# Expert tiles of 96 places instead of 128 in a two-layer encoder with a grouped mixture of experts

### What does this kernel compute?

```python
def _grouped_moe(x, router_w, router_b, w_gu, w_down):
    t = x.reshape(-1, dm)
    logits = (t @ router_w).astype(F32) + router_b.astype(F32)
    probs = jax.nn.softmax(logits, axis=-1)
    grouped = probs.reshape(-1, N_GROUPS, EXPERTS_PER_GROUP)
    group_score = jnp.sum(lax.top_k(grouped, TOP_K)[0], axis=-1)
    g_sel = jnp.argmax(group_score, axis=-1)
    ...
    top_v, top_i = lax.top_k(jnp.where(in_group, probs, -1.0), TOP_K)
    gates = top_v / jnp.sum(top_v, axis=-1, keepdims=True)
    ...
    for e in range(N_EXPERTS):
        gu = t @ w_gu[e]
        h = jax.nn.silu(gu[:, :D_EXPERT]) * gu[:, D_EXPERT:]
        out = out + combine[:, e:e + 1] * (h @ w_down[e]).astype(F32)

def _trunk(x, ...):
    for i in range(DEPTH):
        ...
        x = _layer_norm(ALPHA * x + mix, ln1_g[i], ln1_b[i])
        ffn = _grouped_moe(x, router_w, router_b, moe_w_gu[i], moe_w_down[i])
        x = _layer_norm(ALPHA * x + ffn, ln2_g[i], ln2_b[i])
```

### Which lines change?

The tile of an expert has 96 places. Gathers and scatters name 96 rows; the transposes read 96 rows and write 96 columns; the rounded copies and remainders of tokens and hidden rows are 96 wide in each of their chunks; the stationary operands of the gate, up and down products have 96 columns, and their results 96 rows. The weights, their splitting and the 512 columns that stream through TensorE in each product are as before. A round of places is 96, so the further path is entered when an expert has 97 tokens or more, and it then makes ROUNDS - 1 = 5 further rounds instead of 3.

```diff
-          y_prompt, y_sample, PLACES=P):
+          y_prompt, y_sample, PLACES=96):
...
-                        ins = pe.transpose(ps[:, c // 4, (c % 4) * P:(c % 4 + 1) * P],
-                                           xg[:, j % 2, c * P:(c + 1) * P], ident[:, :])
+                        ins = pe.transpose(ps[:, c // 4, (c % 4) * PLACES:(c % 4 + 1) * PLACES],
+                                           xg[0:PLACES, j % 2, c * P:(c + 1) * P], ident[0:PLACES, 0:PLACES])
...
-                            ins = products(ps[:, 2 + b, :],
+                            ins = products(ps[0:PLACES, 2 + b, :],
...
-                        ins = pe.transpose(ps[:, 4, k * P:(k + 1) * P], h_tok[:, j % 2, k * P:(k + 1) * P],
-                                           ident[:, :])
+                        ins = pe.transpose(ps[:, 4, k * PLACES:(k + 1) * PLACES],
+                                           h_tok[0:PLACES, j % 2, k * P:(k + 1) * P], ident[0:PLACES, 0:PLACES])
...
-                                ins = pe.matmul(ps[:, 5 + half, :], a[:, k, :], w[:, at], start=first and k == 0,
+                                ins = pe.matmul(ps[0:PLACES, 5 + half, :], a[:, k, 0:PLACES], w[:, at], start=first and k == 0,
...
-                    act.activation(xe_hi[:, j % 2, :, :],
-                                   ps[:, 0:2, :].rearrange("p b (c s) -> p (b c) s", c=4), ACT.Copy
-                                   ).then_inc(s_ghi, 1)
+                    act.activation(xe_hi[:, j % 2, :, :].rearrange("p (b c) s -> p b (c s)", b=2),
+                                   ps[:, 0:2, 0:4 * PLACES], ACT.Copy).then_inc(s_ghi, 1)
...
-                    dve.tensor_tensor(xe_lo[:, j % 2, :, :], ps[:, 0:2, :].rearrange("p b (c s) -> p (b c) s", c=4),
-                                      xe_hi[:, j % 2, :, :].bitcast(F32), ALU.subtract).then_inc(s_glo, 1)
+                    halves = lambda a: a[:, j % 2, :, :].rearrange("p (b c) s -> p b (c s)", b=2)
+                    dve.tensor_tensor(halves(xe_lo), ps[:, 0:2, 0:4 * PLACES], halves(xe_hi).bitcast(F32), ALU.subtract
+                                      ).then_inc(s_glo, 1)
...
-                    pool.indirect_dma_start(out=xg[:, j % 2, :], out_offset=None, in_=source,
-                                            in_offset=bass.IndirectOffsetOnAxis(rows_of[:, e, 0:1], 0),
+                    pool.indirect_dma_start(out=xg[0:PLACES, j % 2, :], out_offset=None, in_=source,
+                                            in_offset=bass.IndirectOffsetOnAxis(rows_of[0:PLACES, e, 0:1], 0),
```

More of the change, by code:

```diff
@@ L179, in trunk @@
         of_flat = lambda a: a[:, :, :].rearrange("p c t -> p (c t)")
-        xe_hi = of_flat(xt_hi)[:, 0:2048].rearrange("p (b c s) -> p b c s", b=2, c=KC)
-        xe_lo = of_flat(xt_lo)[:, 0:2048].rearrange("p (b c s) -> p b c s", b=2, c=KC)
+        xe_hi, xe_lo = (of_flat(a)[:, 0:2 * KC * PLACES].rearrange("p (b c s) -> p b c s", b=2, c=KC)
+                        for a in (xt_hi, xt_lo))
         one_hot = of_flat(xt_hi)[:, 2048:3072].rearrange("p (n s) -> p n s", n=2 * NT)
@@ L598, in place_rows @@
                 for part in parts:
-                    ins = pe.matmul(ps[:, 2 * t + half, :], hot[t], part[:, 2 * half:2 * half + 2, :], start=False,
+                    ins = pe.matmul(ps[:, 2 * t + half, :], hot[t][0:PLACES, :], part[0:PLACES, 2 * half:2 * half + 2, :],
+                                    start=False,
                                     stop=last and part is parts[-1])
@@ L898, in four @@
                             w, x = slice(k * CG, (k + 1) * CG), 4 * kh + k
-                            ins = pe.matmul(ps[:, 2 + e, :], x_of[:, e, x, :], w_of[:, kh, w], start=first and x == 0,
+                            ins = pe.matmul(ps[0:PLACES, 2 + e, :], x_of[:, e, x, :], w_of[:, kh, w], start=first and x == 0,
                                             stop=last and x == KC - 1)
@@ L1281, in gathered_hi @@
                     act.wait_ge(s_gtr, e + (c0 + 1))
-                    act.activation(xe_hi[:, j % 2, :, :],
-                                   ps[:, 0:2, :].rearrange("p b (c s) -> p (b c) s", c=4), ACT.Copy
-                                   ).then_inc(s_ghi, 1)
+                    act.activation(xe_hi[:, j % 2, :, :].rearrange("p (b c) s -> p b (c s)", b=2),
+                                   ps[:, 0:2, 0:4 * PLACES], ACT.Copy).then_inc(s_ghi, 1)
                 def silu(e, j):
                     act.wait_ge(s_hl, e * 2 + (SPLIT0[layer] + 2 + HL_CREDIT))
-                    act.activation(silu_g[:, j % 2, :], ps[:, 2 + j % 2, 0:FE], ACT.Silu).then_inc(s_silu, 1)
+                    act.activation(silu_g[0:PLACES, j % 2, :], ps[0:PLACES, 2 + j % 2, 0:FE], ACT.Silu
+                                   ).then_inc(s_silu, 1)
                 def hidden_read(e, j):
                     act.wait_ge(s_htr, e + (c0 + 1))
-                    act.activation(h_hi[:, :, :].rearrange("p k s -> p (k s)"), ps[:, 4, 0:2 * P], ACT.Copy
-                                   ).then_inc(s_ht, 1)
+                    act.activation(h_hi[:, :, 0:PLACES], ps[:, 4, 0:2 * PLACES].rearrange("p (k s) -> p k s", k=2),
+                                   ACT.Copy).then_inc(s_ht, 1)
                 def down_hi(e, j, turn):
@@ L1314, in result_read @@
                         act.wait_ge(s_sca[j % 2], (e - (j % 2)) * 8 + scattered[j % 2] * layer)
-                    act.activation(ye[:, j % 2, :], ps[:, 5:7, :].rearrange("p b n -> p (b n)"), ACT.Copy,
-                                   scale=gate_slot[:, e:e + 1]).then_inc(s_ye, 1)
+                    act.activation(ye[0:PLACES, j % 2, :], ps[0:PLACES, 5:7, :].rearrange("p b n -> p (b n)"), ACT.Copy,
+                                   scale=gate_slot[0:PLACES, e:e + 1]).then_inc(s_ye, 1)
                 def near_result_hi():
@@ L1320, in near_result_hi @@
                     for half in range(2):
-                        act.activation(near_hi[:, 2 * half:2 * half + 2, :],
-                                       ps[:, 5 + half, :].rearrange("p (c n) -> p c n", c=2), ACT.Copy,
-                                       scale=gate_slot[:, E - 2:E - 1]).then_inc(s_lhi, 1)
+                        act.activation(near_hi[0:PLACES, 2 * half:2 * half + 2, :],
+                                       ps[0:PLACES, 5 + half, :].rearrange("p (c n) -> p c n", c=2), ACT.Copy,
+                                       scale=gate_slot[0:PLACES, E - 2:E - 1]).then_inc(s_lhi, 1)
                 def last_result_hi():
@@ L1327, in last_result_hi @@
                     for half in range(2):
-                        act.activation(last_hi[:, 2 * half:2 * half + 2, :],
-                                       ps[:, 5 + half, :].rearrange("p (c n) -> p c n", c=2), ACT.Copy,
-                                       scale=gate_slot[:, E - 1:E]).then_inc(s_lhi, 1)
+                        act.activation(last_hi[0:PLACES, 2 * half:2 * half + 2, :],
+                                       ps[0:PLACES, 5 + half, :].rearrange("p (c n) -> p c n", c=2), ACT.Copy,
+                                       scale=gate_slot[0:PLACES, E - 1:E]).then_inc(s_lhi, 1)
                 def units(e, j, turn, kh):
@@ L1891, in hidden @@
                         dve.wait_ge(s_htr, e + (c0 - 1))
-                    dve.tensor_tensor(h_tok[:, j % 2, :], ps[:, 2 + j % 2, FE:2 * FE], silu_g[:, j % 2, :], ALU.mult
-                                      ).then_inc(s_h, 1)
+                    dve.tensor_tensor(h_tok[0:PLACES, j % 2, :], ps[0:PLACES, 2 + j % 2, FE:2 * FE],
+                                      silu_g[0:PLACES, j % 2, :], ALU.mult).then_inc(s_h, 1)
                 def units(e, j, kh):
@@ L1904, in hidden_lo @@
                     dve.wait_ge(s_ht, e + (c0 + 1))
-                    dve.tensor_tensor(h_lo[:, :, :].rearrange("p k s -> p (k s)"), ps[:, 4, 0:2 * P],
-                                      h_hi[:, :, :].rearrange("p k s -> p (k s)").bitcast(F32), ALU.subtract
-                                      ).then_inc(s_hlo, 1)
+                    dve.tensor_tensor(h_lo[:, :, 0:PLACES], ps[:, 4, 0:2 * PLACES].rearrange("p (k s) -> p k s", k=2),
+                                      h_hi[:, :, 0:PLACES].bitcast(F32), ALU.subtract).then_inc(s_hlo, 1)
                 def step(e, j, left):
@@ L1935, in result_lo @@
                     dve.wait_ge(s_lhi, 4 * layer + 2 * n + half + 1)
-                    dve.scalar_tensor_tensor(out=lo[:, at, :], in0=ps[:, 5 + half, :].rearrange("p (c n) -> p c n", c=2),
-                                             scalar=gate_slot[:, E - 2 + n:E - 1 + n], in1=hi[:, at, :].bitcast(F32),
+                    dve.scalar_tensor_tensor(out=lo[0:PLACES, at, :],
+                                             in0=ps[0:PLACES, 5 + half, :].rearrange("p (c n) -> p c n", c=2),
+                                             scalar=gate_slot[0:PLACES, E - 2 + n:E - 1 + n],
```

(6 more changed lines are left out.)

### What does the profiler show before the change?

One profiled execution on the slowest core, in us unless ns is written; L12 is line 12 of the kernel. 1 busy time (PEld: TensorE's weight loads), 2 busy tenths in 40 slices (PEclk: granted clock), 3 DMA queues, 4 the chain that ended last, 5 costly groups with the idle time before them and its releaser, 6 DMA issues.

```text
span 852.7 us, 10034 instructions
## 1 busy us (share of the span) xinstructions
PE 836.8 (98%) x4022; PEld 683.5 (80%) x4022; DVE 573.8 (67%) x731; ACT 427.0 (50%) x430; POOL 147.6 (17%) x132
## 2 busy tenths in 40 slices
PE   9999999999999999999999999999999999999996
PEld 6888888888888668888876988888888578888873
DVE  4532434356766689999997635415666699999987
ACT  4423232343531368888885231121313388888961
POOL 2400000002300113334323300000000222332213
PEclk9999999999999999999999999999999999999999
DMA  9993223111368399999979833230347599999874
GB/s 339 356 374 99 87 63 98 50 50 52 117 226 337 118 353 378 340 353 351 343 264 342 302 99 99 99 98 1 99 159 310 171 392 345 368 354 327 318 263 176
DMA packets 80693, 193.36 MB, mean 227 GB/s; under 512 B 8100, under 2 KB 8288, under 8 KB 80513
## 3 DMA queue, kind: packets, MB, share of 16 engines
q1 hardware_dynamic: 67488, 159.46, 52.0%
q0 software_dynamic: 13152, 33.19, 10.7%
HBM read 178.95 MB, written 29.38 MB: 244 GB/s over the span
## 4 chain that ended last, share of the span: by engine, by line
PE 89%; DVE 8%; ACT 1%; DMA 1%; issue 0%; SPq 0%; DVEq 0%; ACTq 0%
PE ps L516 61%; PE ps L930 10%; PE ps L871 3%; PE ps L697 2%; PE ps L682 2%; PE ps L899 1%; PE ps L579 1%; DVE xt_lo L1901 1%; DVE w_lo L1453 1%; PE ps L786 1%; DVE ps L1488 1%; DVE stats L1478 1%; PE ps L914 1%; PE ps L779 1%; DMA arena<-in_x_sample 1%; DVE arena L1495 1%
## 5 line engine op out<-in xcount | busy, mean ns | idle before, releaser
L1453 DVE TENSOR_TENSOR w_lo<-arena,w_hi 128x2048 fp32r<-128x2048 f32 x99 | 227.2, 2296 | 121.2 <-ACT w_hi L1129 119.8
L1129 ACT ACTIVATE w_hi<-arena 128x2048 fp32r<-128x2048 f32 x100 | 191.5, 1915 | 157.3 <-PE ps L516 149.8
L516 PE MATMUL ps<-w_hi,xt_hi 128*128 128x512 f32 x480 | 192.5, 401 | 0.0
L516 PE MATMUL ps<-w_hi,xt_lo 128*128 128x512 f32 x480 | 187.5, 391 | 0.0
L516 PE MATMUL ps<-w_lo,xt_hi 128*128 128x512 f32 x480 | 187.1, 390 | 0.0
L516 PE MATMUL ps<-xt_hi,w_hi 128*128 128x512 f32 (+1 forms) x304 | 116.5, 383 | 0.0
L516 PE MATMUL ps<-xt_hi,w_lo 128*128 128x512 f32 (+1 forms) x304 | 115.0, 378 | 0.0
L516 PE MATMUL ps<-xt_lo,w_hi 128*128 128x512 f32 (+1 forms) x304 | 114.9, 378 | 0.0
L516 PEld LDWEIGHTS ps<-w_hi,xt_lo 128*128 128x128 f32 x480 | 90.1, 188 | 19.3
L516 PEld LDWEIGHTS ps<-w_lo,xt_hi 128*128 128x128 f32 x480 | 90.3, 188 | 17.7
L516 PEld LDWEIGHTS ps<-w_hi,xt_hi 128*128 128x128 f32 x480 | 90.2, 188 | 17.5
(11 more groups left out here) (256 smaller groups left out, 1102.9 us busy)
## 6 DMA issues: line engine op xcount, KB each, us to landing
arena<-in_moe_w_gu SPq DMA_DIRECT2D x64, 1024.0 KB, 16.5
arena<-in_moe_w_down SPq DMA_DIRECT2D x32, 1024.0 KB, 17.5
arena<-in_mlstm_w_in SPq DMA_DIRECT2D x16, 1024.0 KB, 6.6
arena<-in_conv_w_in SPq DMA_DIRECT2D x12, 1024.0 KB, 10.5
expert_out<-ln_b POOLq DMA_DIRECT2D x8, 1024.0 KB, 13.7
arena<-expert_out SPq DMA_DIRECT2D x16, 512.0 KB, 7.1
arena<-in_mlstm_w_out SPq DMA_DIRECT2D x4, 1024.0 KB, 5.0
x_of_experts<-arena SPq DMA_DIRECT2D x8, 512.0 KB, 10.3
```

The costliest lines, as they stand in the source:

```text
L516: ins = pe.matmul(out, a, b, start=first and n == 0, stop=last and n == 2)
L1129: act.activation(w_hi[:, parity, :], raw(slot), ACT.Copy).then_inc(s_hi, 1)
L1453: dve.tensor_tensor(w_lo[:, parity, :], raw(slot), w_hi[:, parity, :].bitcast(F32), ALU.subtract).then_inc(s_lo, 1)
```

### How long did it take before?

| what | us |
|---|---|
| time, median of 3 runs (lowest to highest) | 854.56 (854.13 to 855.66) |
| span of the profiled execution | 852.7 |
| TensorE matmuls busy | 836.8 (98%) |
| VectorE busy | 573.8 (67%) |
| ScalarE busy | 427.0 (50%) |
| GpSimd busy | 147.6 (17%) |
| share of TensorE in the chain that ended last | 89% |
| gathers (line 2166) | 32, 1.11 us each on GpSimd |
| scatters (line 2172) | 28, 2.01 us each on GpSimd |
| all DMA | 193.36 MB, mean 227 GB/s |

### Faster or slower?

The edit cost 1.0% of the run time.

The changed kernel takes 863.19 us (862.79 to 865.22, 4 runs) beside 855.08 (854.13 to 855.66, 4 runs) before: ratio 1.0102, 95% interval 1.009 to 1.0115. It is 8 us slower. The path for fuller experts isn't entered in either kernel.

A forecast was written before the change was run, and what follows sets the result against it. TensorE was taken to bound the steady expert stage, ScalarE and VectorE its start. Steady experts 7.0 us plus starts and ends 2.5 made 9.5, less some 1.5: predicted 846.5 us, range 842.5 to 852.8.

The forecast's parts named there:

- 0.27 us an expert: Steady expert stage: ten transposes at three quarters of their time give back 0.27 us; 13 experts in two layers, 7.0 us.
- the rival (the load of 128 stationary columns holds them): Transposes in the steady stage: held at 0.11 us by the unshrunk 128-column load, no gain there, about 852; no chance given.
- a tile of 96 columns leaves that stream as it is: Steady stage: 36 products stream 512 weight columns past the tokens, unchanged by the narrower tile; 8.19 of 9.28 us stay.
- followed TensorE: VectorE, steady stage: the 1.21 us remainder pass shrinks by about 0.27 us, as much as TensorE gains, so VectorE keeps up.
- about 1 us forecast: Start of each expert stage: ScalarE and VectorE passes are the chain; narrower ones give about 1 us a layer.
- 8 after a margin: Whole kernel: 9.5 us of gains, less some 1.5 for weight transfers that must arrive faster and transposes that gain less.
- The rival that was named: Further path: an expert with 97 tokens or more brings 80 turns of at least 9.3 us, above 1600; about 3 in 100.

### Why was the prediction wrong?

**The main cause: TensorE waits behind a path it doesn't take.** The prediction took the path for fuller experts as a cost only where an expert draws 97 tokens. No expert does, and the kernel still pays for the path. Tiles of 96 places make five further rounds of written-out code in place of three, between the last down product of a layer and the first sum of results. A round is 38 products in TensorE's program, each a load and a multiplication: 114 products to jump over before, 190 now. TensorE stood idle there for 4.8 us in layer 0 and 4.3 us in layer 1, with all that the next product needed already there. With TensorE's rounds alone cut back to three, the changed kernel took 850.78 us instead of 863.19. With five rounds in TensorE's program and nothing else changed, the kernel before went from 854.29 to 867.22 us. That is 12.4 and 12.9 us from code that never runs. (Three further rounds of 96 places serve an expert with up to 384 tokens, not all 512: the short path shows the cost, it isn't a remedy.)

Shown are the place, the engine and that the written-out code does it: at three rounds neither layer of either kernel stalls, at five both layers of both do. That the wait is for instructions to be fetched is the reading of it, not measured. Nor is it tested what sets the 4 to 5 us; the DMA engines were full meanwhile (share 1.02 and 1.01 of their time). The Trainium skill, on its page "Runtime: NRT & Kernel Launch", section "Instruction fetch mechanics", says that instructions are fetched ahead in sequence only, in blocks of 256, and that a taken branch to a target outside the window of two such blocks waits for a DMA before anything runs. The traces agree in kind: nothing at three rounds (228 loads and multiplications), the whole stall at four (304) and at five, 862.6 and 863.19 us. They don't settle the size of the window: four rounds are fewer than two blocks hold, and where the branch lies in its block isn't known. The same section also gives TensorE an instruction memory of 2048, and by that figure no jump here would leave it. The trace shows one transfer of 0.02 MB on an instruction queue within each stall, but also one within 3 us of the last down product in both layers of the kernel with short paths, which has no stall; so the transfer alone proves nothing.

**The clock adds to it.** After the idle time TensorE ran at the lower of its two levels, 1.2 GHz in place of 2.4: the one-hot products went 0.43 us apart instead of 0.23, and the first tile's eight products took 2.05 + 3.12 = 5.17 us instead of 0.91 + 1.72 = 2.63. The granted clock was 0.56 of full speed over these sums in layer 0 and 0.54 in layer 1. Idle and clock together are the 6.8 us that layer 1 lost between its last down product and its first norm. Layer 0 lost as much: its last down product ended at 452.1 us, 2.9 earlier than before, its sums began at 456.90 instead of 455.00 and took 5.04 us instead of 2.72, and layer 1's routing began 4.25 us late. The granted clock was 1.00 in the stretch ahead of the stall. Both layers together lost 14.0 us there, 9.1 by standing idle and 4.9 by the slower sums behind it. The rest of the kernel gained 5.7 us, so the profiled executions differ by 8.3 us, 861.0 and 852.7. All of the 14.0 came back when TensorE's path was cut short: that profiled execution takes 847.0 us. The medians with and without the stall are only 12.4 us apart, since most executions with the short path were longer than the profiled one (848.86 to 854.61 us); no trace that was kept shows why.

**The term that was mis-sized: 0.27 us an expert.** The prediction let the transposes shrink by a quarter and held the 36 products for unchanged. The transposes gave back what was forecast: 0.109 us each became 0.083, three quarters, the pace per moving column as before, and the rival (the load of 128 stationary columns holds them) falls. But the step "a tile of 96 columns leaves that stream as it is" failed. With 96 stationary columns, 36 products took 8.34 us instead of 8.19, 0.004 us more each. With the gate and up products widened to 128 columns again, 24 of them took 5.50 us instead of 5.57. So an expert gained 0.11 us, not 0.27, and 26 steady experts 2.9 us, not 7.0. Why a narrower stationary operand slows the product that streams past it stays open. The load itself did get shorter, 188 ns to 162, but it was hidden before. The Trainium skill, page "TensorE: Matmul & The Clock Gate", section "LDWEIGHTS (loading the stationary operand)", has the load go by its columns at 1.2 GHz; by that figure an estimate is 27 ns less for 32 columns. The trace agrees on the difference, 26 ns, not on the durations, which lie some 80 ns above the page's.

**What held.** The remainder of the tokens on VectorE went from 1.214 to 0.948 us and followed TensorE. Routing and the first two experts became 1.06 us shorter in layer 1, against about 1 us forecast. The faster step never waited for weights. In the profiled executions the changed kernel without the stall is 5.7 us shorter than the one before, 847.0 instead of 852.7: 2.9 from the steady experts, 2.1 from the starts of the two layers and the rest from their ends. By the medians less is left. With TensorE's stall out of the way (three rounds for every engine) the kernel took 850.45 us beside 854.29: 3.8 us faster, where the forecast had 8 after a margin. So even without the stall the forecast of 846.5 would have been too low, though inside its range of 842.5 to 852.8.

**The rival that was named** (an expert with 97 tokens takes the further path, put above 1600 us, though its own sum of 80 turns at 9.3 us comes to 1599) was about the right code for the wrong reason: it asked when the path is entered, not what it costs to pass it by. None of the rivals had this cost.

### What carries over to other kernels?

When a parameter sets how often code is written out, count the instructions on each engine, the branches not taken too: here a jump over a long body cost TensorE a wait that no data dependency explains ("issue" in the profile), and the lower clock on top. The wait came as a whole between three rounds and four, so a body that never runs is worth keeping short; a loop over the rounds instead of writing them out would do it, but was not tried here. And here a narrower stationary operand was not free for the product that uses it: read the distance between products, not only their number.

### What did the runs show of the hardware?

- A jump over 3 rounds of 38 products cost TensorE nothing, with tiles of 96 or of 128. Over 4 rounds (tiles of 96) it cost 4.0 to 4.6 us, over 5 rounds 3.9 to 5.3 us (tiles of 96 and of 128).
- After 4.8 and 4.3 us of idle the granted clock was 0.56 and 0.54 of full speed over the next 5 us, and products went 0.43 us apart instead of 0.23.
- ScalarE, VectorE and GpSimd, whose rounds hold fewer instructions, showed no cost at five rounds (850.78 against 850.45 us).
- A product of 512 columns went 0.228 us after the last one with 128 stationary columns and 0.232 us with 96.
- Transposes of float32 went from 0.109 to 0.083 us each with 96 moving columns in place of 128, at the same 128 stationary columns (the rows they read went from 128 to 96 too).
